# Sampled attention scores with one query per partition instead of broadcast query rows, and cached states moved to the pool queue

**Trace summary.** One profiled execution on the slowest core, in us unless ns is written; L12 is line 12 of the kernel. 1 busy time (PEld: TensorE's weight loads), 2 busy tenths in 40 slices (PEclk: granted clock), 3 DMA queues, 4 the chain that ended last, 5 costly groups with the idle time before them and its releaser, 6 DMA issues.

```text
span 2340.5 us, 41784 instructions
## 1 busy us (share of the span) xinstructions
PE 2187.3 (93%) x17594; PEld 2063.2 (88%) x17594; DVE 1353.4 (58%) x2069; ACT 753.3 (32%) x1430; POOL 398.4 (17%) x267
## 2 busy tenths in 40 slices
PE   8998999988899899999998998999999879999997
PEld 7988788877789899999998987887897769999997
DVE  5786567666545655546566565475665646344343
ACT  4333445564443221212223323323322233122221
POOL 1000111011211000000055354154344400000000
PEclk9998999989999999999999999999999889999999
DMA  5343555455468799898578678479568936777874
GB/s 174 146 151 129 159 169 177 159 177 177 156 213 279 264 322 317 276 330 296 181 247 283 194 262 287 147 246 320 169 212 294 318 117 214 269 263 260 270 252 182
DMA packets 293105, 529.93 MB, mean 226 GB/s; under 512 B 19008, under 2 KB 255664, under 8 KB 289584
## 3 DMA queue, kind: packets, MB, share of 16 engines
q1 hardware_dynamic: 281600, 334.41, 43.9%
q10 hardware_dynamic: 5888, 177.91, 20.8%
q0 software_dynamic: 5440, 15.08, 1.8%
HBM read 493.26 MB, written 211.26 MB: 301 GB/s over the span
## 4 chain that ended last, share of the span: by engine, by line
PE 66%; DVE 9%; issue 9%; DMA 7%; ACT 4%; POOL 3%; SPq 0%; ACTq 0%; DVEq 0%; POOLq 0%
PE gp L2453 33%; PE gp L3026 14%; PE gp L2598 5%; DMA uk<-in_dil_k 4%; PE gp L2808 3%; DVE cacc L1682 2%; POOL uq L3132 2%; DMA vs<-in_dil_v 2%; PE mp L2901 2%; PE mp L2976 1%; POOL at_f L3092 1%; ACT w_hi L1086 1%; DVE sc_t L2257 1%; PE mp L2880 1%; PE mp L2869 1%
## 5 line engine op out<-in xcount | busy, mean ns | idle before, releaser
L3026 PE MATMUL gp<-a_hi,w_hi 128*128 128x272 f32 x1152 | 351.0, 306 | 2.0 <-DVE q_t L2183 2.0
L2453 PE MATMUL gp<-a_hi,w_hi 128*128 128x272 f32 x1456 | 307.7, 293 | 29.4 <-DVE cin L1671 10.9
L3026 PE MATMUL gp<-a_lo,w_hi 128*128 128x272 f32 x1152 | 335.0, 292 | 0.0
L3026 PE MATMUL gp<-a_hi,w_lo 128*128 128x272 f32 x1152 | 334.0, 291 | 0.0
L3132 POOL TENSOR_TENSOR uq<-uq,uk 128x1024 f32<-128x1024 f32 x96 | 263.6, 2750 | 281.8 <-DMA uk<-in_dil_k 281.5
L2453 PE MATMUL gp<-a_lo,w_hi 128*128 128x272 f32 x1456 | 303.6, 290 | 0.0
L2453 PE MATMUL gp<-a_hi,w_lo 128*128 128x272 f32 x1456 | 302.6, 289 | 0.0
L2453 PEld LDWEIGHTS gp<-a_hi,w_hi 128*128 128x128 f32 x1456 | 233.5, 191 | 33.6 <-DVE cin L1671 12.6
L3026 PEld LDWEIGHTS gp<-a_hi,w_hi 128*128 128x128 f32 x1152 | 220.2, 192 | 27.3 <-issue 23.8
L2453 PEld LDWEIGHTS gp<-a_hi,w_lo 128*128 128x128 f32 x1456 | 231.4, 191 | 0.0
L2453 PEld LDWEIGHTS gp<-a_lo,w_hi 128*128 128x128 f32 x1456 | 229.7, 191 | 0.0
(11 more groups left out here) (399 smaller groups left out, 4131.0 us busy)
## 6 DMA issues: line engine op xcount, KB each, us to landing
out_dil_ks<-in_dil_k ACTq DMA_DIRECT2D x32, 2044.0 KB
out_dil_vs<-in_dil_v ACTq DMA_DIRECT2D x32, 2044.0 KB
uq<-tmp_rows SPq DMA_DIRECT2D x96, 512.0 KB, 6.2
w_raw<-in_odd_w_in SPq DMA_DIRECT2D x36, 1024.0 KB, 8.4
vs<-in_dil_v SPq DMA_DIRECT2D x67, 512.0 KB, 7.1
w_raw<-in_w_up SPq DMA_DIRECT2D x32, 1024.0 KB, 8.3
w_raw<-in_w_down SPq DMA_DIRECT2D x32, 1024.0 KB, 8.0
uk<-in_dil_k SPq DMA_DIRECT2D x64, 512.0 KB, 7.2
```

Source lines behind the costliest of these rows:

```text
L2453: m = nc.tensor.matmul(gp[:, c, h, 0:HALF], w[:, sl, k, c * P:(c + 1) * P], x[:, k, h * HALF:(h + 1) * HALF], start=n < 2, stop=n >= 46)
L3026: m = nc.tensor.matmul(out, w[:, k, n * P:(n + 1) * P], x[:, k, h * HALF:(h + 1) * HALF], start=k == 0 and j == 0, stop=k == last_k and j ...
```

**Starting point.**

| | before |
|---|---|
| median of 3 runs | 2334.58 us (2334.07 to 2336.56) |
| profiled execution | 2342.32 us, its span 2340.5 us |
| PE / PEld / DVE / ACT / POOL busy | 93% / 88% / 58% / 32% / 17% |
| granted TensorE clock, mean | 0.967 of full speed |
| DMA moved | 529.93 MB, mean 226 GB/s |
| chain that ended last | PE 66%, DVE 9%, issue 9%, DMA 7%, ACT 4%, POOL 3% |
| query rows, broadcast (uq) | 96 issues of 512 KB, median 6.2 us to landing |
| keys (uk) | 64 issues of 512 KB, 7.2 us; 32 of 128 KB, 5.4 us |
| item multiply, GpSimd / sum, VectorE | 96 x 2750 ns / 96 x 1201 ns |

**Computes.**

```python
def window_attn_sample(q, k_cat, v_cat, n_past, dil, slopes, sink):
    steps = jnp.arange(WIN_STEPS + 1)                      # 129 keys for a token
    idx = n_past + jnp.arange(t_len)[:, None] - dil * steps[None, :]
    kg, vg = k_cat[:, jnp.maximum(idx, 0)], v_cat[:, jnp.maximum(idx, 0)]
    scores = jnp.einsum('btkgd,btjkd->btkgj', q, kg) * dh ** -0.5
    ...
    p, lse = softmax_lse(scores, sink)
    return jnp.einsum('btkgj,btjkd->btkgd', p, vg), lse

# odd_mixer: for (window, dil) in ((128, 1), (512, 4), (2048, 16)): 16 heads of 64, caches of `window` rows,
# then the three outputs weighted by their softmax denominators, then odd_w_out
# ssd_scan (layer 0), per sample b and group g of 8 heads:
#   h_last = h0 * exp(sum of dt * a) + B^T (x * dt * decay)          h0: 128 x 512 for each (b, g)
```

**Change tried.** Three things. (1) An item's layout is turned: a partition holds one token of one sample and a quarter of its keys, and item b brings keys 4b to 4b+3 of each quarter for all samples, with four DMAs of 128 KB. The query rows come from TensorE (ScalarE spreads the columns, TensorE transposes them, ScalarE copies them to q_b), with no trip through DRAM and no broadcast DMA; GpSimd multiplies in place in the key buffer. Scores are turned back by 16 small matmuls a quarter instead of 3 transposes. (2) Five key buffers instead of three query and two key buffers; keys are loaded two slots ahead instead of one. (3) In mlp0 the kept rows and the cached states move from SyncE's queue to GpSimd's, one state load at a time.

```diff
 # SyncE, mlp0: cached_states(n) and its calls are removed (loads of x3_raw, b3, eas3, hs_r; stores of ssm_s)
-            for n in range(NG["mlp0"], NG["mlp0"] + 5):
-                cached_states(n)
             sp.wait_ge(hs_out, 16 * N_ITEMS)
             for z in range(N_TAIL):
-                items = ITEM_AT.get(z + 1, ())
+                items = ITEM_AT.get(z + 2, ())
 # SyncE, load_item
-                sp.wait_ge(row_stored, 16 * (6 * qd + (0, 2, 3)[g] + 1))
-                wait(sp, item_done, n - 2)
-                rows = q_rows(qd, g)[b * NT:(b + 1) * NT].rearrange("t f -> (t f)")
-                sp.dma_start(uqs[n % 3].rearrange("p t f -> p (t f)"),
-                             rows.rearrange("(o f) -> o f", o=1).to_broadcast([P, NT * 256])).then_inc(item_in[n % 3], 16)
-                wait(sp, item_mul, n - 1)
-                src = a[f"dil{g}_k"][b].rearrange("(i r) f -> i r f", r=DIL[g])
-                w = NT if g else 1
-                sp.dma_start(uk[:, n % 2, 0:w], src[:, 0:w, cols]).then_inc(item_in[n % 3], 16)
+                wait(sp, item_done, n - N_KEYS + 1)          # N_KEYS = 5
+                rows = a[f"dil{g}_k"].rearrange("b (q i r) f -> i r (b q) f", q=4, r=DIL[g])
+                for i in range(4):
+                    src = rows[4 * b + i, 0:NT if g else 1, :, cols]
+                    if g == 0:
+                        src = src.to_broadcast([NT, NS, 256])
+                    sp.dma_start(uks[n % N_KEYS][:, i], src).then_inc(item_in[n % N_KEYS], 16)
 # ScalarE, new: two copies for each of the 12 (quarter, group) pairs
+            def spread_q(qd, g):
+                wait(act, row_stored, 16 * (3 * qd + min(g, 1)))
+                act.wait_ge(drained, chunk0(ENTRY["q", g, qd]) + 2)
+                for c in range(2):
+                    z = nc.scalar.activation(q_spread[:, c].rearrange("p (t b k) -> p t b k", t=NT, b=NB),
+                                             q_t[g][:, c, SEQ:R].rearrange("p (b t o) -> p t b o", t=NT, o=1).to_broadcast([P, NT, NB, 4]),
+                                             ACT.Copy)
+                z.then_inc(q_spread_done, 1)
 # ScalarE, small_out("rq")
-                    nc.scalar.activation(row1[:], M[0:NS, 0:2 * P], ACT.Copy).then_inc(small_done, 1)
-                    act.dma_start(dst, row1[:]).then_inc(row_stored, 16)
+                    wait(act, item_mul, 8 * (3 * qd + x - 1))
+                    nc.scalar.activation(q_b[:, (3 * qd + x) % 2], M[:, 0:2 * P], ACT.Copy).then_inc(small_done, 1)
 # TensorE, small("rq"), small("ss")
-                        m = nc.tensor.transpose(M[0:NS, c * P:(c + 1) * P], t[:, c, SEQ:R], ident[:])
+                        m = nc.tensor.transpose(M[:, c * P:(c + 1) * P], q_spread[:, c], ident[:])
-                    for g in range(3):
-                        m = nc.tensor.transpose(M[:, g * P:(g + 1) * P], sc_t[:, g], ident[:])
+                    for k in range(4):
+                        rows = turned_ident[:, NS * k:NS * k + NS]
+                        for h in range(4):
+                            m = nc.tensor.matmul(M[NS * h:NS * h + NS, 0:384].rearrange("p (g k i) -> p g k i", g=3, k=4)[:, :, k], rows,
+                                                 sc_t[:].rearrange("p g (h i) -> p g h i", h=4)[:, :, h], start=True, stop=True)
 # VectorE, item_out
-                nc.vector.tensor_reduce(sc_t[:, g].rearrange("p (h n) -> p h n", n=NS)[:, :, b * NT:(b + 1) * NT].rearrange("p h t -> p t h"),
-                                        uqs[n % 3].rearrange("p t (h e) -> p t h e", e=HEAD_DIM), AX.X,
+                nc.vector.tensor_reduce(sc_t[:, g].rearrange("p (h i) -> p i h", h=4)[:, 4 * b:4 * b + 4],
+                                        uks[n % N_KEYS].rearrange("p i (h e) -> p i h e", e=HEAD_DIM), AX.X,
                                         ALU.add).then_inc(item_done, 1)
 # GpSimd, the item's multiply
-                    pool.wait_ge(item_in[n % 3], 32 * (n // 3 + 1))
-                    k = uk[:, n % 2] if g else uk[:, n % 2, 0:1].to_broadcast([P, NT, 2 * P])
-                    nc.gpsimd.tensor_tensor(uqs[n % 3], uqs[n % 3], k, ALU.mult).then_inc(item_mul, 1)
+                    if b == 0:
+                        pool.wait_ge(small_done, NTH["rq", qd, g] + 1)
+                    pool.wait_ge(item_in[n % N_KEYS], IN_BEFORE[n % N_KEYS] + 64 * (n // N_KEYS + 1))
+                    rows = q_b[:, (3 * qd + g) % 2:(3 * qd + g) % 2 + 1].to_broadcast([P, 4, 2 * P])
+                    nc.gpsimd.tensor_tensor(uks[n % N_KEYS], uks[n % N_KEYS], rows, ALU.mult).then_inc(item_mul, 1)
 # GpSimd, in mlp0, new
+            pool.wait_ge(rows_kept, 32 + 32 * NG_SSM)
+            for r in range(3):
+                rows = slice(NS * r, NS * r + NS)
+                pool.dma_start(x3_raw[rows], x_kept.rearrange("g p f -> p g f")).then_inc(c1_in, 16)
+                pool.dma_start(b3[rows], b_kept.rearrange("g p f -> p g f")).then_inc(c1_in, 16)
+            pool.dma_start(eas3[:].rearrange("p b h -> p (b h)"), eas_kept).then_inc(c1_in, 16)
+            def load_state(m):
+                pool.wait_ge(c1_in, 16 * (24 + m))
+                pool.dma_start(hs_r[:, m % N_HS].rearrange("p h e -> p (h e)"), a["h0"][m // NB][:, m % NB]).then_inc(c1_in, 16)
+            pool.wait_ge(c1_in, 16 * 7)
...
+            for m in range(N_HS - 1):
+                load_state(m)
+            for m in range(N_ITEMS):
+                wait(pool, hs_out, 16 * m)
+                if m + N_HS - 1 < N_ITEMS:
+                    load_state(m + N_HS - 1)
+                pool.wait_ge(state_done, 4 * NG_SSM + m + 1)
+                pool.dma_start(o["ssm_s"][m // NB][:, m % NB], hs_r[:, m % N_HS].rearrange("p h e -> p (h e)")).then_inc(hs_out, 16)
```

More of the change, by code:

```diff
@@ L256 @@
 N_HS = 5
[L257 to L260, removed]
 DIL = (1, 4, 16)
@@ L388 @@
             ITEM_AT.setdefault(_b + _s + _i * _n // 8, []).append((24 * _qd + 8 * _g + _i, _qd, _g, _i))
+N_KEYS = 5
+IN_BEFORE = [0, 0, 0] + [16 * len(range(n, len(SSD), 3)) for n in range(2)]
 def build(nc, a, o, scratch):
@@ L424, in build @@
         U0 = pos
+        turned_ident = ones
         xbc = at("xbc", pos, [P, XC, R]); pos += XC * ROW
@@ L525, in build @@
         pt1 = over_a("pt1", [P, 4, P])
-        row1 = over_a("row1", [NS, 2 * P])
+        q_spread = over_a("q_spread", [P, 2, P])
+        row1 = q_spread[0:NS].rearrange("p c n -> p (c n)")
         st1 = over_a("st1", [P, 2, 2, 2, 16])
@@ L537, in build @@
         uk = over_a("uk", [P, 2, NT, 2 * P])
-        uqs = [uq[:, 0], uq[:, 1], uq2[:]]
+        uks = [uk[:, 0], uk[:, 1], uq[:, 0], uq[:, 1], uq2[:]]
         vs = [over_a("vs0", [P, 4, 2 * P])]
@@ L543, in build @@
         sp_n = over_a("sp_n", [3 * NS, P])
+        q_b = over_a("q_b", [P, 2, 2 * P])
         sms1 = eps_col[:, 4:8]
@@ L578, in build @@
             vs.append(at(f"vs{2 + n}", A0 + 4096 * n, [P, 4, 2 * P]))
-        vs += [uk[:, 0], uk[:, 1], *uqs]
+        vs += uks
         q = pos
@@ L647, in build @@
         z_silu = sem("z_silu")
+        q_spread_done = z_silu
         gated = sem("gated")
@@ L682, in build @@
         vn_stored = sem("vn_stored")
-        item_in = [sem(f"item_in{n}") for n in range(3)]
+        heads_in = [sem(f"heads_in{n}") for n in range(3)]
+        item_in = [sem("item_in0"), sem("item_in1"), sem("item_in2"), heads_in[0], heads_in[1]]
         item_mul = sem("item_mul")
@@ L703, in build @@
         a_row_done = sem("a_row_done")
-        heads_in = [sem(f"heads_in{n}") for n in range(3)]
         hs_in = sem("hs_in")
@@ L780, in rows_stored @@
             eng.wait_ge(v_stored[2], 64 * 4)
[L781 to L786, removed]
+            eng.wait_ge(row_stored, 16 * 12)
         def pad_rows(g):
@@ L983, in body @@
                                 sp.dma_start(w_raw[:, s], src).then_inc(w_loaded[s], 16)
[L984 to L1008, removed]
+                turns(sp, 4, body)
             mlp_loads(0)
@@ L1046, in load_v @@
                     sp.wait_ge(mm_done, chunk0(ENTRY["o", 0, 2]))
-                elif RING[U] < 12:
-                    sp.wait_ge(item_mul, 96)
                 else:
-                    sp.wait_ge(item_done, 96)
+                    sp.wait_ge(item_done, 96 - (95 - (RING[U] - 10)) % N_KEYS)
                 src = a[f"dil{g}_v"][4 * half:4 * half + 4].rearrange("b (i r) f -> r i b f", r=DIL[g])[t, :, :, cols]
@@ L1432, in body @@
                         if lay == 0 and j == 0 and i == 0:
-                            act.wait_ge(x_in, 16 * 10)
+                            act.wait_ge(c1_in, 16 * 7)
                             lo = slice(2 * NS, 3 * NS)
@@ L1495, in small_out @@
                 M = mp[:, 3]
-                if kind in ("rq", "rk"):
-                    seq = 6 * qd + {("rq", 0): 0, ("rk", 0): 1, ("rq", 1): 2, ("rq", 2): 3, ("rk", 1): 4, ("rk", 2): 5}[kind, x]
-                    wait(act, row_stored, 16 * seq)
+                if kind == "rq":
```

(46 more changed lines are left out.)

**Predicted.** The prediction took TensorE to bound the kernel, with items reaching it through other engines. Gains of 10 + 7 + 4 + 7 + 3 us, minus 1 us of added work, made 30 us: 2304 us, range 2288 to 2323.

**Outcome.** The edit cost 7.1% of the run time.

The changed kernel takes 2501.01 us (2498.62 to 2506.68, 4 runs) against 2334.32 us: ratio 1.0708, 95% interval [1.0691, 1.0725]. The change makes the kernel 7% slower. The profiled execution has a span of 2497.2 us, 156.7 us more than before.

A forecast was written before the change was run, and what follows sets the result against it.

The forecast's parts named there:

- the 1 us charged for all that the change adds: Cost term: two ScalarE copies and a wait per query group, 64 small matmuls, four SyncE DMA issues per item; 1 us.
- the forecast's own other side: Odd layer: key issues fill SyncE's queue, or ScalarE's wait delays splits and softmax; about 2345 us; slower by over 0.2%: 0.07.
- It loads keys two slots ahead into five buffers, so SyncE should hardly wait for items: SyncE's queue, odd layer: claimed the longer key lead nearly ends its waits for items; no separate size given.
- The 3 us at the start of mlp0: Start of mlp0: GpSimd's queue starts the kept rows about 6 us earlier, winning 3 of TensorE's 8.0 us wait.
- The 28 us for values, softmax, smaller waits and clock in the odd layer: TensorE in the odd layer: gains of 10 us values, 7 softmax, 4 score transposes and residual adds, 7 steadier clock.
- The 7 us for a steadier clock: TensorE in the odd layer: 7 us gained from some 20 us of reduced clock.

**Why the prediction was wrong.**

The forecast was 2304 us (2288 to 2323) with a chance of 0.07 for slower; the changed kernel takes 2501.01 us against 2334.32 us.

- **The main cause, which the forecast did not see: the shape of the key loads. The step that failed is the 1 us charged for all that the change adds, the four DMA issues for each item among it.** The forecast counted the bytes and the issues of these loads, but not how a load is spread over the DMA engines; the shape alone cost some 158 us. In the new layout the address pattern of each key load begins with a dimension of 4. While SyncE's queue issues only such loads, the DMA share is 0.27 of 16 engines at 96 to 97 GB/s, and an issue takes 1.31 us instead of 0.43 us. 384 loads of 128 KB are 50.3 MB, which at 96 GB/s need 524 us; the layer's weights and values need those engines as well, and stand behind the keys in SyncE's in-order queue. So TensorE's waits for values went from 14.5 to 94.2 us, and ScalarE's waits for weights from 13.3 to 138.8 us. With the same bytes loaded by patterns that begin with 32, the changed kernel took 2342.7 us (1.0024 of before) instead of 2501.01. On the kernel before, with its 512 KB key loads cut in four and a 4 put in front of every key load, the time was 2547.37 us (1.091); with the same number of loads and 128 in front it was 2338.58 us (1.0017). That agrees with the Trainium skill, "DMA: Bandwidth & Descriptors", section "Why a DMA increments its semaphore by 16 and not by 1": the number of engines of a copy is the largest number up to 16 that divides the slowest dimension of both of its patterns, which is 4 here, and 16 for 32 or 128. The Trainium skill's "DMA: Bandwidth & Descriptors", section "Rules for kernel authors", names a leading broadcast of c copies, the case of group 0, as one that confines a copy to at most c engines. The share of 0.27 fits 4 of 16; no view here names single engines.
- **"The 384 key issues of about 0.6 us fill SyncE's queue": the forecast's own other side, right in place and wrong in cause and price.** It gave 2345 us. The queue did fill, but with issues of 1.31 us that are pushed back by the engines. The count of issues as such costs next to nothing: 192 more of them on the kernel before added 4 us, at 0.43 us each. That the repaired kernel then took 2342.7 us, near 2345, does not bear that account out: there the issues took 0.43 us, and what it lacked is the next step.
- **"It loads keys two slots ahead into five buffers, so SyncE should hardly wait for items": wrong, and the second largest error.** The longer lead was booked as part of the gain. In the kernel with the load shape repaired the queue still waited 220.1 us for sums, since at two slots the keys come to its head before one of the five buffers is free, and values and weights wait behind them. With one slot ahead, the other parts kept, it waited 99.5 us for sums, TensorE no longer waited for values at all, and the time was 2312.24 us (0.9883 of before) instead of 1.0024. The second slot costs about 1.4%, more than the 1.2% that the repaired change wins without it.
- **The 3 us at the start of mlp0: right in mechanism, four times too small.** The kernel before with only the states and kept rows moved to GpSimd's queue took 2326.14 us (0.9949 of before): 12 us, with an interval of 8 to 16 us. The trace shows the 8.0 us wait for the weight split cut to 1.6 us and the odd layer's first matmul at 1131.0 us instead of 1139.4 us; from first to last matmul the odd layer is 4.6 us shorter as well (790.9 against 795.5 us in one profiled execution of each), for which no cause was shown.
- **The 28 us for values, softmax, smaller waits and clock in the odd layer: about half of it was there to be had.** Repaired and one slot ahead, the changed kernel is 26 us faster than the kernel before, of which 12 us are the states', so the items' new layout with its five buffers gives some 14 us. The big waits went as forecast or better: all 14.5 us of TensorE's waits for values (10 were booked), the softmax's from 14.2 to 6.3 us over the layer (7 were booked), those for VectorE's residual adds from 9.8 to 5.6 us, while the score transposes' stayed at 2.7 us (4 were booked for both). The 7 us for a steadier clock were not told apart: the median of the runs' mean granted clock was 0.973 against 0.970. But new waits took some of it back: 6.8 us, once, at the layer's start for VectorE's drain of the value columns, and 11.2 instead of 5.2 us in front of the transposes that wait for the split of the merged outputs. In the kernel as changed none of this could show.
- **The added copies and matmuls in the same 1 us: small, as charged.** In the changed kernel TensorE waited 11.6 us, in two waits, for the spread queries; with the load shape repaired that wait does not show among those above 0.6 us, so it came with the slow loads and not with the copies themselves.

**What to carry to other kernels.**

Before a load is re-cut, write down the first dimension of both of its address patterns: 128 or 32 rows in front of four of something cost next to nothing (4 us), four in front of 32 rows lost 9% of this kernel, at equal bytes, packets and issues. In a profile the sign is a DMA share that sits on a low plateau with work queued, issue times that grow for every load in the queue, and more waits for data at less traffic. And in an in-order queue, loading further ahead than there are free buffers moves a wait in front of other loads: look at what the queue itself waits for before lengthening the lead. More buffers for the longer lead might help as well; no run here tried it.

**What was unexpected in the hardware.**

- The issue of a load is slowed by the other loads in the queue: weight loads of unchanged shape took 1.29 us to issue in the changed kernel, 0.50 us before and 0.43 us with the key loads repaired.
- At a DMA share of 0.27, a good quarter of the engines, 96 to 99 GB/s of 1 KB packets went through in one 4 us stretch after another, and 128 KB at that rate (1.32 to 1.37 us) give nearly the 1.31 us of an issue: the issuing queue ran in step with the transfer.
- Late data cost clock as well: TensorE ran at a granted clock of 1.00, stood idle for 12.1 us from 1226.2 us on, and when it started again at 1238.3 us the granted clock was 0.50, the lower of its two levels (1.2 GHz), so that all its work up to 1244 us (5.7 us) went at half speed. Over the odd layer the mean is 0.89 against 0.96, and TensorE is busy some 30 us longer.
